# A hybrid decoder step on one core: the memory roots' matmul moves from slot 7 to slot 9

**Trace summary.** The page is one execution under the profiler, slowest core; times in us unless marked ns, Lnnn a source line. Parts: engine busy times, 40 slices in busy tenths (PEclk is TensorE's granted clock), DMA queues, the critical chain, the costliest instruction groups (busy, mean ns, idle before and its releaser), DMA issues.

```text
span 1024.2 us, 24053 instructions
## 1 busy us (share of the span) xinstructions
PE 1001.9 (98%) x8103; PEld 982.1 (96%) x8103; DVE 724.6 (71%) x2687; ACT 441.4 (43%) x1169; POOL 55.6 (5%) x122
## 2 busy tenths in 40 slices
PE   7899999999999999999999999999999999999995
PEld 7899999999999999999999999999999999999995
DVE  5683267677788877778777667577774786588874
ACT  5673222322333333443343544325565365545552
POOL 0100000000000000000000001000000100000002
PEclk9999999999999999999999999999999999999998
DMA  8864289988878877776866686899661524234424
GB/s 271 276 183 120 65 248 268 291 260 249 253 219 265 253 234 230 229 218 206 247 198 182 190 256 191 227 284 279 193 196 55 157 77 150 94 103 145 124 84 167
DMA packets 254522, 203.33 MB, mean 199 GB/s; under 512 B 12481, under 2 KB 207671, under 8 KB 253751
## 3 DMA queue, kind: packets, MB, share of 16 engines
q1 hardware_dynamic: 253934, 200.67, 65.7%
q10 hardware_dynamic: 464, 1.12, 0.3%
HBM read 189.98 MB, written 11.76 MB: 197 GB/s over the span
## 4 chain that ended last, share of the span: by engine, by line
PE 91%; DMA 2%; DVE 2%; ACT 2%; issue 2%; POOL 0%; DVEq 0%; SPq 0%; POOLq 0%; ACTq 0%
PE z L1101 71%; PE z L1127 8%; PE o_ps L1197 2%; PE s_ps L1160 2%; PE t_ps L1147 2%; DMA w_raw<-in_w_mem_kv_dram 2%; PE t_ps L1187 1%; PE s_ps L1165 1%; PE o_ps L1202 1%; DVE w_lo L1685 1%; PE s_ps L1033 1%; PE o_ps L1206 1%; PE o_ps L1246 1%; ACT w_hi L1355 1%; DMA pages<-in_cache_mem_k_dram 1%
## 5 line engine op out<-in xcount | busy, mean ns | idle before, releaser
L1101 PE MATMUL z<-act_hi,w_hi 128*128 128x260 f32 (+1 forms) x2048 | 442.1, 292 | 1.1 <-DVE w_lo L1685 1.1
L1101 PE MATMUL z<-act_hi,w_lo 128*128 128x260 f32 (+1 forms) x2048 | 423.1, 283 | 0.0
L1101 PE MATMUL z<-act_lo,w_hi 128*128 128x260 f32 (+1 forms) x2048 | 422.2, 283 | 0.0
L1101 PEld LDWEIGHTS z<-act_hi,w_hi 128*128 128x128 f32 x2048 | 322.2, 189 | 7.3 <-issue 2.8
L1101 PEld LDWEIGHTS z<-act_lo,w_hi 128*128 128x128 f32 x2048 | 320.7, 189 | 0.0
L1101 PEld LDWEIGHTS z<-act_hi,w_lo 128*128 128x128 f32 x2048 | 320.3, 189 | 0.0
L1685 DVE TENSOR_TENSOR w_lo<-w_raw,w_hi 128x512 fp32r<-128x512 f32 x302 | 207.2, 688 | 134.7 <-ACT w_hi L1355 133.7
L1355 ACT ACTIVATE w_hi<-w_raw 128x512 fp32r<-128x512 f32 x302 | 186.3, 626 | 201.6 <-PE z L1101 173.6
L1874 DVE CUSTOM_DVE_ANT_0 pages<-pages,q_bc 128x128 f32<-128x128 f32 x640 | 144.5, 288 | 23.0 <-DMA pages<-in_cache_k_win_dram 14.1
L1903 DVE SCALAR_TENSOR_TENSOR v_acc<-pages,dec_a,v_acc 128x256 f32<-128x256 f32 x224 | 94.5, 479 | 1.9 <-DMA pages<-in_cache_v_diff_dram 1.8
L1482 ACT ACTIVATE probs<-probs,st_n 128x128 f32<-128x128 f32 (+3 forms) x48 | 26.8, 558 | 80.1 <-DVE st_n L1813 79.6
(11 more groups left out here) (236 smaller groups left out, 1123.3 us busy)
## 6 DMA issues: line engine op xcount, KB each, us to landing
w_raw<-in_w_in_dram SPq DMA_DIRECT2D x224, 256.0 KB, 4.5
pages<-in_cache_k_diff_dram SPq DMA_DIRECT2D x128, 256.0 KB, 4.9
pages<-in_cache_v_diff_dram SPq DMA_DIRECT2D x128, 256.0 KB, 3.8
w_raw<-in_w_out_dram SPq DMA_DIRECT2D x64, 256.0 KB, 2.9
w_raw<-in_w_mem_kv_dram SPq DMA_DIRECT2D x32, 256.0 KB, 6.1
cat<-in_x_prompt_dram SPq DMA_DIRECT2D x8, 1024.0 KB, 7.9
q_bc<-q_rows_dram SPq DMA_DIRECT2D x32, 256.0 KB, 6.6
pages<-in_cache_mem_k_dram SPq DMA_DIRECT2D x16, 256.0 KB, 6.5
```

What stands on the lines that cost most here:

```text
L1101: last = nc.tensor.matmul(zb[:, bank, 0:b - a], lhs[:, w], rhs[:, kt, a:b], start=(kt == 0 and m == 0), stop=(kt == KT - 1 and m == 2))
```

**Starting point.**

| | before |
|---|---|
| time, median of 3 runs | 1022.38 us (1022.37 to 1022.41) |
| span of the profiled execution | 1024.2 us |
| TensorE matmul, busy | 1001.9 us (98%) |
| VectorE, busy | 724.6 us (71%) |
| ScalarE, busy | 441.4 us (43%) |
| TensorE's share of the chain that ended last | 91% |
| HBM traffic | 197 GB/s over the span |

**Reference program.**

```python
def rms_norm(x, g):
    xf = x.astype(jnp.float32)
    y = xf * lax.rsqrt(jnp.mean(xf * xf, axis=-1, keepdims=True) + EPS)
    return (y * g.astype(jnp.float32)).astype(x.dtype)

def memory_kv(mem, g_mem, w_mem_kv):
    B = mem.shape[0]
    m = rms_norm(mem, g_mem)
    kv = jnp.einsum('bmd,de->bme', m, w_mem_kv).reshape(B, N_MEM, 2, H_MEM, HEAD_DIM)
    return kv[:, :, 0], kv[:, :, 1]
...
hp = rms_norm(yp, g_norm[l])
qd, kd, vd, gd, qw, kw, vw, gw, qm, gm = split_projection(hp, w_in[l])
...
om = memory_attn(qm, mk, mv)
yp = yp + gated_merge(od, gd, ow, gw, om, gm, g_subln[l], lam_init, w_out[l], yp.dtype)
...
y_prompt = rms_norm(yp, g_final)
```

**Patch.** The job that writes, spreads and copies the roots stands in slot 9, not 7. The eviction of tile 0 moves from slot 8 to 10 and its transposes from slot 10 to 11; the eviction of tile 1 moves from slot 9 to 10 and its transposes from slot 11 to 12. No instruction is added or taken away.

```diff
@@ -310,7 +310,7 @@
     put(2, "mem", "squares")
-    put(7, "mem", "rstd")
+    put(9, "mem", "rstd")
     put(11, "consts")
@@ -320,9 +320,9 @@
         if UNIT_OF[n] not in PAIR_AT:
-            put(s + (4, 1)[n] if n < 2 else s, "evac", n, 0.65 if kind in ("gd", "gw") else 1.3 if kind == "gm" else 0.0)
+            put(s + (6, 2)[n] if n < 2 else s, "evac", n, 0.65 if kind in ("gd", "gw") else 1.3 if kind == "gm" else 0.0)
         if kind in ("mk", "mv", "kd", "kw", "vd", "vw"):
-            put(s + (6, 3)[n] if n < 2 else s + (2 if n < FIRST_IN else 1), "nat", n)
+            put(s + (7, 4)[n] if n < 2 else s + (2 if n < FIRST_IN else 1), "nat", n)
```

**Forecast.** TensorE, busy 98% of the span, was taken to bound the kernel. 1.0 us of wait and 1.7 us of clock summed to 2.7 us saved, a little given back later: 1019.9 us, range 1018.8 to 1021.7.

**After the run.** Change in run time: +0.26%.

| | before | after |
|---|---|---|
| time, median of 10 runs | 1022.39 us (1021.70 to 1025.24) | 1026.23 us (1023.79 to 1028.25) |
| span of the profiled execution | 1024.2 us | 1025.1 us |
| mean granted TensorE clock of it | 0.994 | 0.993 |

The ratio is 1.0026 with a 95% interval of 1.0015 to 1.0036. It is an estimate of its own and not the quotient of the two medians, which is 1.0038; the ratios of the experiments differ from their medians in the same way. By both the changed kernel is slower, by 0.26 to 0.38%: outside the forecast range, and on the other side.

A forecast was written before the change was run, and what follows sets the result against it.

The forecast's parts named there:

- 1.0 us less waiting: TensorE's wait for the roots' diagonals: 3.2 us after quarter 7 was to become about 2.2 us in slot 9.
- 1.7 us of clock won back: After the wait the granted clock averaged 0.58 over 4 us, losing 1.7 us; it was expected to stay at 2.4 GHz.
- a little given back later: A small unsized loss taken off the 2.7 us saved.
- Quarters 8 and 9 run while the diagonals are late: Their weights were split long before; at about 1.4 us a quarter, both would end at about 28.4 us.
- A wait of 3.2 us becomes one of about 2.2 us: Slot 9: quarter 12's weights land at 28.5 to 29.5 us; splits and diagonals bring the matmul to about 30.6 us.
- a queue that had run low: Load queue at 30 to 31 us, a sign for quarter 12's weights landing at 28.5 to 29.5 us.
- The 3.2 us at the start: TensorE's wait of 3.19 us after quarter 7 for diagonals VectorE writes behind quarter 10's low split, ended at 28.5 us.
- The clock stays up: With the idle stretch cut and two quarters run in it, TensorE's clock stays at 2.4 GHz, saving 1.7 us.
- The way to the other side: Quarter 12's weights land only at about 31.5 us, TensorE waits some 5 us, clock falls: about 1024.3 us; slower 0.04.
- The moved evictions and transposes hold nothing up: Evictions and transposes moved by one or two slots hold up nothing on TensorE.

**Why the forecast was wrong.**

The forecast was 1019.9 us, from 1.0 us less waiting and 1.7 us of clock won back, with a little given back later. The kernel took 1026.23 us against 1022.39.

**The main cause.** TensorE waits for the diagonals of the memory roots, and VectorE writes them behind the split of the weights that stand ahead of them. The change puts them behind the weights of quarter 12 instead of quarter 10 (a quarter is the 12 matmuls of a memory tile in one slot). In the changed kernel's trace those came 4.5 us later (29.86 against 25.34 us), 3.7 us of it behind quarter 11, because 1 MB of prompt tokens is loaded in between; quarters 8 and 9, which now run first, fill only about 2.8 us. TensorE stands still for 3.43 us where a second trace of the kernel before waits 1.36 us (0.82 us with the job alone put back in slot 7), its clock falls to 1.2 GHz in that wait, and it stays there for 5.5 us of work. Of the 10 timed runs of the changed kernel 8 have a mean granted clock of 0.995 or less, of 47 of the kernel before 6. A matmul that stands behind all this starts at 53.73 us instead of 49.41, 4.3 us later; the timed medians differ by 3.84 us. With the job still in slot 9, writing the diagonals early, ahead of those weights, brought the time to 1022.53 us, 0.9999 of before, and sending that prompt tile behind the weights brought it to 1021.97 us, 0.9990 of before.

**Quarters 8 and 9 run while the diagonals are late: right.** They did, up to 28.3 us. That was worth little, because in the second trace of the kernel before there were only 1.36 us to fill.

**"A wait of 3.2 us becomes one of about 2.2 us": wrong in both numbers.** This is the step that failed: the estimate of when the weights of quarter 12 land, from which the 2.2 us are worked out. The forecast had them at 28.5 to 29.5 us in a run where those of quarter 11 were there at 27.9, that is 0.6 to 1.6 us behind them. In the six traces with that order of loads where the split of quarter 12 waited for its weights, it starts 3.2 to 3.7 us behind that of quarter 11. The first trace of before, from which the forecast was made, showed why: a 1 MB load of prompt tokens is issued at 18.76 us, ahead of the weights of quarter 12 at 19.65.

```profile
18.76 0.85 SPq L918 DMA_DIRECT2D cat<-in_x_prompt_dram  x1
19.65 8.29 SPq L832 DMA_DIRECT2D w_raw<-in_w_mem_kv_dram  x4
```

That load was put at nothing in the sum; at the 300 to 350 GB/s of that stretch it takes 3.0 to 3.5 us. The same trace holds the landing too: the first of the four weight loads, that of quarter 12, landed 11.7 us after its issue; the view of it alone:

```profile
L832 SPq DMA_DIRECT2D w_raw<-in_w_mem_kv_dram x1: 2666/2666/2666, 19.7 to 19.7; - x1
...
DMA to landing us min/median/max: 11.7/11.7/11.7
```

That is 31.35 us, and not 28.5 to 29.5. The fall to 137 GB/s at 30 to 31 us, which the forecast took for a queue that had run low, came while this load was still on its way. The Trainium skill, "DMA: Bandwidth & Descriptors", section "Two DMAs through the same engine are not ordered", says that within one queue of a DMA engine descriptors start in order, though a later one can complete before an earlier one has finished writing. The traces agree as far as they go: with the tile moved behind, the same split started at 26.88 us instead of 29.86.

**The 3.2 us at the start was no usual wait.** The forecast took the one trace of before as the kernel. Its weights of quarter 10 were 2 us late (split at 27.10 us against 25.15 in a second trace), its clock had fallen, and its span of 1024.2 us was longer than the median time of runs without a profile, 1022.38 us. A span is part of a run, so it should have been the shorter of the two; that was the sign that this was not a usual run. Both terms of the sum, 1.0 us of wait and 1.7 us of clock, were thus gains on a loss that a usual run does not have: the second trace waits 1.36 us at the full clock. Of 47 more timed runs of the kernel before, 41 have a mean granted clock of 0.996 or 0.997, as that one has (0.996); the first trace had 0.994.

**The clock stays up: wrong, and the mechanism came out on the other side.** The forecast knew that the lower clock is the larger term and gave it to the changed kernel as a gain. It fell there instead, and for longer: 0.50 from 31.7 to 37.2 us, which costs 2.75 us by estimate. With the wait filled by 24 matmuls that nobody reads it stayed at 1.00, the diagonals came as late as in the changed kernel, and the later matmul named above came 2.6 us earlier. The timed runs give 0.8 us by the ratios (1.0018 instead of 1.0026, with intervals that overlap) and 2.5 us by the medians. The Trainium skill, "TensorE: Matmul & The Clock Gate", section "HAM oscillation — how this bites in real kernels", tells of a kernel whose waits for loads throttle the engine, so that the next work starts at the lower clock. The changed kernel's trace agrees: behind 3.43 us of waiting the roots' matmul took 1.22 us at the lower clock. In the first trace of before, with 3.19 us of waiting, the clock fell only when work had begun again: the same matmul took 0.70 us, and 0.50 was granted from 29.6 us. Behind waits of 0.55 to 1.36 us it stayed at 1.00.

**The way to the other side was named and given too little.** The forecast's counter-case was weights of quarter 12 that land only at about 31.5 us, a wait of some 5 us instead of 3.2 and a clock that falls all the same, at 1024.3 us and with 4% for slower. In kind that is what happened, and 31.5 us was right for the trace at hand (31.35). Its price, 1.9 us, was set against a run that had the long wait and the low clock already; against the usual runs of before the same chain costs 3.84 us.

**The moved evictions and transposes hold nothing up: right.** With the job back in slot 7 and these left where the change put them the kernel took 1022.64 us, ratio 1.0000 (0.9992 to 1.0009). They begin to matter once the wait is gone: with the diagonals written in slot 6 the transposes of tile 0 waited 0.94 us for the eviction, and the time was 1022.53 us, ratio 0.9999.

**What stays open.** Why the weights of quarter 10 come at 24.7 us in one run and at 27.1 in another, how the 3.84 us divide between the wait and the clock, and what the kernel before would take with the prompt tile sent behind the weights.

**What to carry to other kernels.**

Before a job is moved to a later slot, look at what stands ahead of it on every engine that takes part, down to the load in the queue behind which that work's data comes; a wait moves with the job, and can grow. Hold the span of the profiled run against the timed runs before building on any wait in it: if the span alone is longer than the median, the trace is not of a usual run. If the clock follows the wait, ask how often it falls, not how much it cost in one trace.

**What the runs showed of the hardware that was not expected.**

A wait of nearly the same length left the clock low for different times. In the first trace of before, with 3.19 us of waiting, 0.50 was granted from 29.6 to 33.0 us and began 0.6 us after TensorE had work again. In the changed kernel, with 3.43 us of waiting, it was granted from 30.3 to 37.2 us and began inside the wait. What decides between the two is not shown.

```profile
29.60:33.00 3.40, 3.40 (x18) 3.40 (x17) 1.56 (x5) 0.73 (x2) 0.00 (x0) 0.50 0.84 220
...
30.30:37.20 6.90, 5.46 (x23) 5.29 (x24) 4.66 (x9) 3.23 (x5) 0.75 (x2) 0.51 1.02 373
```

The first row is the trace of before, the second that of the changed kernel. And issuing loads can hold the issuing engine for long: the issue of four weight loads took 7.75 us in the changed kernel's trace, 6.09 us with the job back in slot 7. The profile puts 2.9 us of the former and 2.6 us of the latter down to waits for VectorE's low splits, which free the buffers of the weights; what the rest is spent on is not shown.

```profile
19.29 6.09 SPq L832 DMA_DIRECT2D w_raw<-in_w_mem_kv_dram  x4
```
